# The last 512 columns of the second output projection computed with the fp32 weights as the stationary operand, in a two-layer trunk on eight cores

### What is the reference?

```python
D_MODEL, SEQ, DEPTH, EPS, CONV_WIDTH = 2048, 512, 2, 1e-6, 3     # float32 throughout

def short_conv_mixer(xn, w_in, conv_w, conv_b, w_out):           # layer 1
    b_gate, c_gate, u, gate = jnp.split(xn @ w_in, 4, axis=-1)
    cu = c_gate * u
    y = causal depthwise convolution of cu, width 3, + conv_b
    return (b_gate * y * jax.nn.silu(gate)) @ w_out              # w_out: 2048 x 2048

def reference(...):
    x = x + stick_breaking_mixer(rmsnorm(x, norm_g[0]), ...)     # layer 0
    x = x + short_conv_mixer(rmsnorm(x, norm_g[1]), ...)         # layer 1; its last product is f @ w_out
    return x
```

### Which lines change?

The fourth block of 512 columns of the second output projection is computed natively: its weights come as four pieces `("o", 0, i)` of 128 output features, loaded in turn with the four wide pieces of the third block. The very last load is made as two DMAs of half a piece with semaphores of their own. TensorE adds the residual by one matmul of `x1` with the identity and then 16 fp32 matmuls with 64 streaming columns for each of the four tiles, placed between the halves of the third wide block. ScalarE copies each result out and stores it from its own queue into a second output `out_t` (128 x 4 x 64), which the host transposes into place. The products read `f`, which is now kept in four buffers, one for each group of channels, in place of one that was reused. Context and the hunks on layout of memory and names are left out.

```diff
@@ -101,7 +103,8 @@
 BANKS_X1T = (5, 7, 5, 7)
 BANKS_OWN = (6, 4)
 BANKS_NATIVE = (0, 1)
-BANKS_OUT1 = (6, 0, 1, 4)
+BANKS_OUT1 = (6, 0, 1)
+BANKS_OUT_T = (4, 5, 7, 3)
 BANK_BGT = 2
 BANK_RSB = 3
...
@@ -130,7 +133,8 @@
     for stage in range(STAGES * (D // WIDE)):
         own, native = wide(W_IN1 + stage), natives(stage)
         late += own + native if stage == 0 else [what for pair in zip(own, native) for what in pair]
-    late += [what for w in range(W_OUT1, W_END) for what in wide(w)]
+    late += [what for w in range(W_OUT1, W_END - 1) for what in wide(w)]
+    late += [what for i, piece in enumerate(wide(W_END - 1)) for what in (piece, ("o", 0, i))]
     for kt in range(KT):
         if kt >= 2 and kt % 2 == 0 and kt // 2 + 3 < len(gates):
...
@@ -240,6 +249,8 @@
         rsb = sb("rs_all", [P, Q])
         diag = sb("rs_diagonal", [P, Q])
         small = sb("small", [P, 32])
+        f2 = sb("f2", [P, GROUP, BLOCKS, BLOCK])
+        f = (f0, f1, f2, f3)
         rs_own, rs_1, ssq = small[:, 0:1], small[:, 1:2], small[:, 2:3]
         rs_t, ssq_1 = small[:, 4:8], small[:, 12:16]
         rsn = small[:, 16:28].rearrange("p (a n) -> p a n", a=3)
...
@@ -332,6 +344,8 @@
             def source(what):
                 kind, g, i = what
+                if kind == "o":
+                    return w_n[STAGES * D // P + i]
                 return {"k": w_k, "g": w_g, "v": w_v}[kind][g] if kind in "kgv" else w_wide[g, i] if kind == "wide" else w_n[GROUP * g + i]
             for n, what in enumerate(LOADS):
...
@@ -345,14 +359,18 @@
                 elif SLOT_OF[n] >= SLOTS:
                     sp.wait_ge(u_done, KT)
-                sp.dma_start(slot(what), source(what)).then_inc(landed[SLOT_OF[n]], 16)
-
-            for m in range(D // WIDE):
+                if n < len(LOADS) - 1:
+                    sp.dma_start(slot(what), source(what)).then_inc(landed[SLOT_OF[n]], 16)
+                else:
+                    sp.dma_start(slot(what)[:, 0:PART], source(what)[:, 0:PART]).then_inc(landed[SLOT_OF[n]], 16)
+                    sp.dma_start(slot(what)[:, PART:PIECE], source(what)[:, PART:PIECE]).then_inc(end_landed, 16)
+
+            for m in range(WIDE_OUT):
                 sp.wait_ge(out_ready, m + 1)
                 for half in range(2):
                     rows = slice(OWN // 2 * half, OWN // 2 * (half + 1))
                     sp.dma_start(out[rows, WIDE * m:WIDE * (m + 1)], x1[rows, WIDE * m:WIDE * (m + 1)]).then_inc(stored, 16)
-            sp.wait_ge(stored, 2 * (D // WIDE) * 16)
+            sp.wait_ge(stored, (2 * WIDE_OUT + GROUP) * 16)
         @block.gpsimd
         def _(pool):
...
@@ -564,7 +582,19 @@
             def f_high(j):
                 act.wait_ge(conv_steps, CONV_OPS * (j + 1))
-                nc.scalar.copy(fs[:, GROUP * j:GROUP * (j + 1), 0:OWN].rearrange("p k (a n) -> p k a n", a=BLOCKS), f[:, :, :, :]).then_inc(f_hi, 1)
+                nc.scalar.copy(fs[:, GROUP * j:GROUP * (j + 1), 0:OWN].rearrange("p k (a n) -> p k a n", a=BLOCKS), f[j][:, :, :, :]).then_inc(f_hi, 1)
+
+            def out_copy(i):
+
+                act.wait_ge(out_t_done, i + 1)
+                if i == 0:
+                    act.wait_ge(c_ready, D // WIDE)
+                    act.wait_ge(cu_ready, D // WIDE)
+                nc.scalar.copy(out_sb[:, i, :], ps[:, BANKS_OUT_T[i], 0:OWN]).then_inc(out_t_copied, 1)
+
+            def out_store(i):
+                act.wait_ge(out_t_copied, i + 1)
+                act.dma_start(out_t[:, i, :], out_sb[:, i, :]).then_inc(stored, 16)
             for w in range(W_OUT0, W_END):
                 for i in range(HALVES):
...
@@ -593,7 +623,14 @@
                     if w > W_OUT1 and i == 3:
                         m = w - W_OUT1 - 1
                         move_low(2 * D // WIDE + m, w - 1, BANKS_OUT1[m])
-            move_low(2 * D // WIDE + D // WIDE - 1, W_END - 1, BANKS_OUT1[-1])
+                    if w == W_END - 1 and i in (5, 7):
+                        out_copy((i - 5) // 2)
+            out_copy(2)
+            for i in range(GROUP - 1):
+                out_store(i)
+            move_low(2 * D // WIDE + WIDE_OUT - 1, W_END - 1, BANKS_OUT1[-1])
+            out_copy(GROUP - 1)
+            out_store(GROUP - 1)
         @block.vector
         def _(dve):
...
@@ -940,7 +977,7 @@
                                 f_low(j)
                     if w > W_OUT1 and i == 3:
                         out_add(w - W_OUT1 - 1)
-            out_add(D // WIDE - 1)
+            out_add(WIDE_OUT - 1)
         @block.tensor
         def _(pe):
...
@@ -1166,6 +1203,23 @@
                     last = nc.tensor.matmul(ps[:, BANKS_NATIVE[stage % STAGES], Q * i:Q * (i + 1)], weights[:, kt, :], x1g[:, kt, :],
                                             start=kt == 0, stop=kt == KT - 1)
                 last.then_inc(n_done, 1)
+
+            def out_native(i, k0=0, k1=KT):
+
+                to = ps[:, BANKS_OUT_T[i], 0:OWN]
+                weights = slot(("o", 0, i)).rearrange("p (k m) -> p k m", k=KT)
+                if k0 == 0:
+                    wait_landed(pe, ("o", 0, i))
+                    if i == 0:
+                        pe.wait_ge(low_added, STAGES * (D // WIDE))
+                    nc.tensor.matmul(to, x1[0:OWN, OUT_COLUMNS + P * i:OUT_COLUMNS + P * (i + 1)], ident[0:OWN, 0:OWN], start=True, stop=False)
+                else:
+                    pe.wait_ge(end_landed, 16)
+                for kt in range(k0, k1):
+                    last = nc.tensor.matmul(to, weights[:, kt, :], f[kt // GROUP][:, kt % GROUP, :, :].rearrange("p a n -> p (a n)"),
+                                            start=False, stop=kt == KT - 1)
+                if k1 == KT:
+                    last.then_inc(out_t_done, 1)
             pe.wait_ge(consts, 3)
             keep_warm(WARM_UP)
...
@@ -1235,16 +1289,20 @@
                         native(stage, i)
                         if i == 1:
                             spread(1, BANK_RSB)
-            for m in range(D // WIDE):
-
-                pe.wait_ge(*((low_added, STAGES * (D // WIDE) - 1), (cs_ready, D // WIDE), (cu_ready, D // WIDE),
-                             (low_added, STAGES * (D // WIDE)))[m])
+            for m in range(WIDE_OUT):
+
+                pe.wait_ge(*((low_added, STAGES * (D // WIDE) - 1), (cs_ready, D // WIDE), (cu_ready, D // WIDE))[m])
                 for i in range(HALVES):
                     if m == 0 and i % 2 == 0:
                         pe.wait_ge(f_lo, i // 2 + 1)
                     wide_own(W_OUT1 + m, i, BANKS_OUT1[m], fs)
+                    if m == WIDE_OUT - 1 and i in (1, 3, 5):
+                        out_native(i // 2)
+                    if m == WIDE_OUT - 1 and i == 5:
+                        out_native(GROUP - 1, 0, KT // 2)
                     if m == 0 and i == 3:
                         b_transposed(D // WIDE - 1)
+            out_native(GROUP - 1, KT // 2, KT)
 def own_tokens(core, halo):
...
@@ -1280,11 +1339,12 @@
         "w_wide": np.concatenate(
             [wide(sb_in[:, 0:D]), wide(sb_in[:, 3 * D:4 * D])[0:WIDE_GATES], wide(np.asarray(inputs["sb_w_out"])[0])]
             + [kind[j:j + 1] for j in range(D // WIDE) for kind in (gate, b)]
-            + [wide(np.asarray(inputs["sc_w_out"])[0])]),
+            + [w_out[0:WIDE_OUT]]),
         "w_k": np.ascontiguousarray(sb_in[:, D:2 * D].reshape(KT, P, HEADS, P).transpose(0, 3, 2, 1)).reshape(KT, P, D),
         "w_v": np.ascontiguousarray(sb_in[:, 2 * D:3 * D]).reshape(KT, P, D),
         "w_g": narrow(sb_in[:, 3 * D:4 * D])[GROUP * WIDE_GATES:],
-        "w_n": np.concatenate([kind[GROUP * j:GROUP * (j + 1)] for j in range(D // WIDE) for kind in (c, u)]),
+        "w_n": np.concatenate([kind[GROUP * j:GROUP * (j + 1)] for j in range(D // WIDE) for kind in (c, u)]
+                              + [narrow(np.asarray(inputs["sc_w_out"])[0])[GROUP * WIDE_OUT:]]),
     }
     in_maps = []
     for core in range(CORES):
...
@@ -1301,10 +1361,12 @@
     order = ("x_k", "x_v", "x_q", "x_own", "mask", "params", "w_wide", "w_k", "w_v", "w_g", "w_n")
     nc = bacc.Bacc("TRN2", target_bir_lowering=False, num_devices=CORES)
     args = [nc.dram_tensor(name, in_maps[0][name].shape, F32, kind="ExternalInput").ap() for name in order]
-    args.append(nc.dram_tensor("out", (OWN, D), F32, kind="ExternalOutput").ap())
+    args.append(nc.dram_tensor("out", (OWN, OUT_COLUMNS), F32, kind="ExternalOutput").ap())
+    args.append(nc.dram_tensor("out_t", (P, GROUP, OWN), F32, kind="ExternalOutput").ap())
     trunk(nc, *args)
     r = run_bass_kernel_spmd(nc, in_maps, core_ids=list(range(CORES)))
     result = np.empty((SEQ, D), np.float32)
     for core in range(CORES):
-        result[own_tokens(core, 0)] = r.results[core]["out"]
+        result[own_tokens(core, 0), 0:OUT_COLUMNS] = r.results[core]["out"]
+        result[own_tokens(core, 0), OUT_COLUMNS:] = r.results[core]["out_t"].transpose(2, 1, 0).reshape(OWN, WIDE)
```

(23 more changed lines are left out.)

### What does the profiler show before the change?

The page is one execution under the profiler, slowest core; times in us unless marked ns, Lnnn a source line. Parts: engine busy times, 40 slices in busy tenths (PEclk is TensorE's granted clock), DMA queues, the critical chain, the costliest instruction groups (busy, mean ns, idle before and its releaser), DMA issues.

```text
span 646.5 us, 10273 instructions; the slowest of 8 cores (642.7 to 646.5 us)
## 1 busy us (share of the span) xinstructions
PE 624.3 (97%) x4374; PEld 553.7 (86%) x4374; DVE 351.8 (54%) x475; ACT 297.7 (46%) x376; POOL 1.2 (0%) x9
## 2 busy tenths in 40 slices
PE   6999999999999999999999999999999999999796
PEld 5655999999999999999999965689999999999553
DVE  3787443343554363333433389972665554654996
ACT  4665433333438172332332277853444444244584
POOL 0000000000000000000000000000000000000000
PEclk8899999999999999999999999999999999999699
DMA  8999999964578542777676599999999999999993
GB/s 238 323 341 332 335 321 334 328 226 164 186 238 269 189 155 96 222 229 227 213 228 212 173 309 336 340 338 340 328 334 341 338 331 340 333 338 333 341 336 123
DMA packets 28736, 178.66 MB, mean 276 GB/s; under 512 B 3404, under 2 KB 3532, under 8 KB 8140
## 3 DMA queue, kind: packets, MB, share of 16 engines
q1 hardware_dynamic: 23712, 168.90, 78.9%
q10 hardware_dynamic: 4980, 9.12, 4.6%
HBM read 177.48 MB, written 0.52 MB: 275 GB/s over the span
## 4 chain that ended last, share of the span: by engine, by line
PE 74%; DMA 19%; DVE 4%; ACT 2%; SPq 1%; issue 0%; DVEq 0%
DMA ring<-w_wide 19%; PE ps L1166 14%; PE ps L1059 11%; PE ps L957 11%; PE ps L1123 9%; PE ps L1032 8%; PE ps L1142 8%; PE ps L970 8%; DVE w_low L292 2%; PE ps L1089 2%; PE ps L1075 1%; ACT w_high L377 0%; ACT softplus_sb L428 0%; SPq L348 0%; DVE z_masked L670 0%; ACT softplus_sb L424 0%
## 5 line engine op out<-in xcount | busy, mean ns | idle before, releaser
L292 DVE TENSOR_TENSOR w_low<-ring,w_high 128x1024 fp32r<-128x1024 f32 x156 | 186.0, 1220 | 122.1 <-ACT w_high L377 121.7
L377 ACT CAST w_high<-ring 128x1024 fp32r<-128x1024 f32 x156 | 158.3, 1047 | 145.9 <-PE ps L957 49.9
L1166 PEld LDWEIGHTS ps<-x_gained,ring 128*128 128x128 f32 x768 | 89.1, 192 | 1.7
L1166 PE MATMUL ps<-x_gained,ring 128*128 128x72 f32 x768 | 88.3, 274 | 0.0
L1059 PE MATMUL ps<-qp,x_halves 128*128 128x288 f32 (+2 forms) x528 | 78.5, 297 | 0.0
L1142 PEld LDWEIGHTS ps<-u,ring 128*128 128x128 f32 x512 | 68.6, 191 | 3.0
L1059 PEld LDWEIGHTS ps<-qp,x_halves 128*128 128x128 f32 x528 | 69.2, 190 | 0.0
L1142 PE MATMUL ps<-u,ring 128*128 128x72 f32 x512 | 66.9, 266 | 0.0
L1123 PE MATMUL ps<-a,x_halves 128*128 128x180 f32 (+5 forms) x432 | 63.3, 303 | 0.0
L1032 PE MATMUL ps<-q_scaled,ring 128*128 128x72 f32 x512 | 62.9, 271 | 0.1
L1032 PEld LDWEIGHTS ps<-q_scaled,ring 128*128 128x128 f32 x512 | 61.9, 192 | 0.4 <-issue 0.3
(11 more groups left out here) (132 smaller groups left out, 669.2 us busy)
## 6 DMA issues: line engine op xcount, KB each, us to landing
ring<-w_wide SPq DMA_DIRECT2D x78, 1024.0 KB, 25.5
ring<-w_n SPq DMA_DIRECT2D x24, 1024.0 KB, 23.0
ring<-w_k SPq DMA_DIRECT2D x16, 1024.0 KB, 37.3
ring<-w_v SPq DMA_DIRECT2D x16, 1024.0 KB, 7.3
ring<-w_g SPq DMA_DIRECT2D x8, 1024.0 KB, 8.4
last_x<-w_wide SPq DMA_DIRECT2D x6, 1024.0 KB, 27.1
x_raw<-x_k ACTq DMA_DIRECT2D x16, 256.0 KB, 9.4
x_raw<-x_v ACTq DMA_DIRECT2D x16, 256.0 KB, 4.9
```

Source lines behind the costliest of these rows:

```text
L292: return engine.tensor_tensor(wl[:, n % SPLITS, :], raw_part(w, i), wh[:, n % SPLITS, :].bitcast(F32), ALU.subtract)
L377: nc.scalar.copy(wh[:, n % SPLITS, :], raw_part(w, i)).then_inc(w_hi, 1)
L1166: last = nc.tensor.matmul(ps[:, BANKS_NATIVE[stage % STAGES], Q * i:Q * (i + 1)], weights[:, kt, :], x1g[:, kt, :], start=kt == 0, stop=kt ...
```

### How fast was the old version?

| | us |
|---|---|
| time, median of 3 runs | 649.15 (647.44 to 649.36) |
| profiled execution, its own time | 648.22 |
| its span, slowest core (cores: 642.7 to 646.5) | 646.5 |
| TensorE busy (matmuls) | 624.3 |
| VectorE busy | 351.8 |
| ScalarE busy | 297.7 |
| moved by DMA | 178.66 MB, mean 276 GB/s |

### What was predicted before the run?

DMA transfers were to set the pace, the last megabyte landing at about 636.5 us; a shorter tail would end the span at 643.7 instead of 646.5, so 2.8 us off 649.15 gives 646.4, range 644.8 to 648.6 us.

### Faster or slower?

The kernel needs nearly the same time, 0.27% more.

The changed kernel takes 650.45 us, median of 13 runs (649.68 to 651.64), where the kernel before takes 648.87 (13 runs): ratio 1.0027, 95% interval 1.0019 to 1.0035. It is slower by 0.27%, 1.6 us, in place of 2.8 us faster. The profiled execution took 650.96 us.

What follows compares the result with a forecast made beforehand.

Steps and rivals of the forecast that it cites:

- The step that failed: TensorE near the end: 64 native products take 7.0 us in place of 9.2 for 32 wide ones, so it does not limit.
- The last data land as before: End of the transfers: bytes and ring slots unchanged, last megabyte at about 636.5 us, last wide piece in the 634.06 place.
- The splits are over at 637.5 us: Last wide pieces: two casts and two subtractions, 1.07 + 2.35 us, end at 637.5.
- Half a native tile ahead of the last wide products costs half a microsecond, and the half behind them 0.9 us: TensorE's last native tile: first half may move the end from 643.2 to 643.7; last eight native products take 0.9 after 638.7.
- The tail, copy 0.6, additions 1.4, store 2.5: After the last four wide products at 638.7 us: copy 0.6, additions 1.4 and store 2.5 end at 643.2.
- The gain of 2.8 us if TensorE is not in the way: Whole kernel: 2.8 us go, 646.4 us for the measured 649.15, with TensorE not the limit.
- The strongest way to slower: TensorE falls to its lower clock with less work between landings, casts held back: 4 us more, 650.4 us; slower given 0.07.

### Why was the prediction wrong?

The main cause of the slower time is TensorE's time for the fp32 products: the four native tiles take 16.3 us of it, where the forecast had 7.0, and from 622 us to its last product on the slowest core TensorE has no pause left. On every one of the eight cores that stretch is the same, and the core ends 27.1 to 27.2 us after its start, whenever its data landed: in another execution of it one core had its last wide piece 5.4 us later than another and ended 1.5 us later. With a quarter of those products left out, 3.6 us of TensorE's work, the kernel was 3.0 us faster than the changed one on the same chip (644.3 against 647.3 us).

**The step that failed: "the 64 native products take 7.0 us in place of 32 wide ones of about 0.29 us, 9.2: TensorE does not become the limit".** The 7.0 came from a row of the chain, 3.52 us for x32, read as 32 products. A native tile has 16 products. The count is of the profile's records, and an fp32 product leaves two of them, each with a weight load, where an fp32r product leaves one. The time of a product was thus put at half of what it is. The page before had the means to see it: it counts 768 matmuls on the line of the native input projections, in the ring's slots alone, where the code has 8 x 4 x 16 = 512 products. The two programs differ by 104 matmuls, 4478 less 4374: 4 x 16 x 2 for the products and 8 for the residual, less 32 wide ones. In the changed kernel a tile is 3.71 us of products and 0.36 of residual, 4.07 in all, so a block of four is 16.3 us against 9.2: 7.1 us more for an engine that, before, had 3.1 us of pauses in the twenty from 620. In the Trainium skill, "FP8 and Floating Point Precision", section "TensorE Precision Notes", a true fp32 product is four passes through the array. No run here shows the passes; the traces show two records to a product and 3.71 / 16 = 0.23 us for one of 64 streamed columns, which is what a whole fp32r product of 512 columns takes at full clock (1.92 us for eight, 0.24).

**The last data land as before: held within 1.4 us.** The last wide piece was forecast for 634.0 us and its cast began at 634.46 on core 0 and 635.39 on core 5; the DMA share of core 5 is 0.95 from 630 to 635, and the bytes are the same.

**The splits are over at 637.5 us: held within 1.4.** They ended at 638.8 on core 5. They no longer mattered: TensorE came to their products 3.8 us later, at 642.6.

**Half a native tile ahead of the last wide products costs half a microsecond, and the half behind them 0.9 us: too small in TensorE's time.** The first is 2.3 us of work (0.36 + 1.93) and the second 1.9. Moved behind the wide block the first half does not vanish but ends the program itself, with the shorter tail, and the kernel was about 0.9 us faster (1.0014 against 1.0028 of the kernel before, with intervals that overlap).

**The tail, copy 0.6, additions 1.4, store 2.5: held.** It was 0.6, 1.4 and 2.6.

**The gain of 2.8 us if TensorE is not in the way: about right.** With one fp32 product in sixteen kept and the rest left out, the kernel was 2.4 us faster than the one before (643.2 against 645.6 us).

**The strongest way to slower was the wrong one.** It was put down to a lower clock for lack of work. On the slowest core of the changed kernel the granted clock is 0.99 to 1.00 from 620 us on; there is too much work, not too little. The clock did fall, on some cores, with half of the products left out, and with 15 of 16, and there it gave part of the gain back.

The four buffers of `f`, the stores from ScalarE's queue and the load in two halves were kept in the three runs with fewer products, whose medians lie 0.3 to 2.4 us below the kernel before on the same chip (0.3, which is within the noise, with half of the products; 1.0 with three quarters; 2.4 with one in sixteen). They were not tried alone, so a cost of some tenths of a microsecond in them stays open. Of the 3.6 us of work left out with a quarter of the products, 0.6 did not come off; the slowest core of that run waited 0.2 and 0.4 us for splits in two places, which is as much, but other cores were not followed.

### What carries over to other kernels?

Divide the records of a row by the products in the code before using a duration of it: an fp32 product with 128 x 128 weights is two records and costs about 0.23 us here at full clock, with 32 streamed columns or with 64, as much as an fp32r product of 512. When work is moved from a full engine to one with pauses, add up the receiver's work over the whole stretch that remains (here the 24.3 us from 622.0 to 646.3 are 16.3 for the tiles and 8.0 for the quarters of the wide block, with nothing between) and not only the pauses. Where the sum leaves nothing over, moving less may be better, but no run here shows it: the kernel with a quarter of the products left out was 1.0 us below the kernel before, and a correct kernel would still have to do that quarter in some way.

### What did the runs show of the hardware that was not expected?

The pace of a native product does not depend on the streamed columns: 19 records in 2.12 us with 32 columns and with 64, 0.11 us each, and the page counts as many weight loads as matmuls (4478 of each). In the Trainium skill, "TensorE: Matmul & The Clock Gate", section "LDWEIGHTS (loading the stationary operand)", a weight load takes, in ns, its number of columns divided by 1.2, which is 107 ns for 128. The traces agree, with 0.11 to 0.12 us from one record to the next.

The granted clock fell on an engine without a pause between its records. With 32 streamed columns in place of 64 the records of TensorE filled every microsecond from 619.7 us on, 10 or 11 of them in each up to 623, and the clock of the slowest core still went from 1.00 to 0.50 at about 622.9 us, and stayed there through most of the rest: a tile went from 3.71 to 6.96 us, eight wide products from 1.92 to 3.57, and the kernel was 9.2 us slower than the changed kernel with all columns (656.5 against 647.3 us, on two chips on which the kernel before differs by 0.3). With 64 columns, at the same pace of records, the clock held at 1.00 on all eight cores from 620 to 640 us. With half of the products left out, the cores whose clock fell had waited 0.4 to 1.7 us for data, but one that had waited 0.6 us kept full speed to its last product; with 32 columns there was no wait at all. The traces show the fall and its price, not its cause. Less streamed per weight load is not less time, and here it was a good deal more.
